# Twelve of the 31 taps of a depthwise convolution as diagonal matmuls on TensorE

## The diff under test

For prompt groups, taps 19 to 30 leave VectorE. G, the float32 input of the convolution, is split in GH (its bf16 copy, by ScalarE) and GL (the bf16 of the difference, by VectorE). For each tap and channel block, ScalarE scales a bf16 identity by the tap's weights, in a ring of six tiles, and TensorE multiplies it with GH and with GL, and adds up in one PSUM bank. VectorE adds that bank to its accumulator right after tap 0. VectorE's remaining taps are cut in two parts, 0 to 11 and 12 to 18. The sample group keeps all 31 taps on VectorE. The two buffers hb become one.

```diff
@@ -23,6 +23,7 @@
 EPS = 1e-6
 NCORES = 8
 RELAX_SAME_ENGINE_RAW = False
+NPE_CONV = 12
 ENG_LNAFF = "pool"
 ENG_CONVC = "pool"
 
@@ -235,6 +236,7 @@
         RW = sb(es, "RW", [128, 32768], BF16)
         ident = sb(es, "ident", [128, 128], F32)
         ones_bf = sb(es, "ones_bf", [128, 128], BF16)
+        identb = sb(es, "identb", [128, 128], BF16)
         ones32 = sb(es, "ones32", [128, 128], F32)
         mhalf = sb(es, "mhalf", [128, 512], F32)
         cA = sb(es, "cA", [128, 128], F32)
@@ -296,6 +298,7 @@
                                              compare_op=ALU.not_equal, fill=1.0, base=0, channel_multiplier=1),
            reads=["ident"], writes=["ident"])
         op("pool", lambda h: h.memset(ones_bf[:], 1.0), writes=["ones_bf"])
+        op("act", lambda h: h.activation(out=identb[:], in_=ident[:], func=AF.Copy), reads=["ident"], writes=["identb"])
         op("pool", lambda h: h.memset(ones32[:], 1.0), writes=["ones32"])
         op("pool", lambda h: h.memset(mhalf[:], -0.5), writes=["mhalf"])
 
@@ -379,7 +382,12 @@
 
                 NM = 256
                 NPOOL = 0
-                hb = [sb(sm, "hb%d" % i, [128, 8, NM], BF16) for i in range(2)]
+                hb1 = sb(sm, "hb", [128, 8, NM], BF16)
+                hb = [hb1, hb1]
+                GH = sb(sm, "GH", [128, 2, 30 + NM], BF16)
+                GL = sb(sm, "GL", [128, 2, 30 + NM], BF16)
+                NDG = 6
+                dgr = [sb(sm, "dg%d" % i, [128, 128], BF16) for i in range(NDG)]
                 sq = sb(sm, "sq", [128, 8, NM], BF16)
                 uT = sb(sm, "uT", [128, 4, NM], BF16)
                 cat = [sb(sm, "cat%d" % i, [128, 8, NM], BF16) for i in range(2)]
@@ -525,6 +533,8 @@
                         func=AF.Copy), writes=[("ps", b), "CXS"])
 
                 op("pool", lambda h: h.memset(G[0][:, :, 0:30], 0.0), writes=[("G", 0)])
+                op("pool", lambda h: h.memset(GH[:, :, 0:30], 0.0), writes=["GH"])
+                op("pool", lambda h: h.memset(GL[:, :, 0:30], 0.0), writes=["GL"])
                 op("pool", lambda h: h.memset(CX[0][:, :, 0:2], 0.0), writes=[("CX", 0)])
 
                 groups = [(g * NM, NM, "p") for g in range(TP // NM)] + [(TP, TS, "s")]
@@ -535,7 +545,7 @@
                     t0, n, kind = groups[gi]
                     par = gi % 2
                     samp = kind == "s"
-                    d = dict(t0=t0, n=n, samp=samp, par=par, h=hb[par], hk=("hb", par), cat=cat[par], ck=("cat", par))
+                    d = dict(t0=t0, n=n, samp=samp, par=par, h=hb[par], hk=("hb", 0), cat=cat[par], ck=("cat", par))
                     if samp:
                         d["a3"] = lambda ap: ap.rearrange("p (q t) -> p q t", q=NQ)
                         d["gdst"] = lambda c: GS[:, c, :, 30:38]
@@ -652,6 +662,11 @@
                     Gc, Gp = d["G"], GI[gi - 1]["G"]
                     op("act", lambda h: h.activation(out=Gc[:, :, 0:30], in_=Gp[:, :, NM:NM + 30], func=AF.Copy),
                        reads=[GI[gi - 1]["Gk"]], writes=[d["Gk"]])
+                    if NPE_CONV > 0:
+                        op("act", lambda h: h.activation(out=GH[:, :, 0:30], in_=GH[:, :, NM:NM + 30], func=AF.Copy),
+                           reads=["GH"], writes=["GH"])
+                        op("act", lambda h: h.activation(out=GL[:, :, 0:30], in_=GL[:, :, NM:NM + 30], func=AF.Copy),
+                           reads=["GL"], writes=["GL"])
 
                 def st_PCa(gi):
                     d = GI[gi]
@@ -709,6 +724,13 @@
                            reads=[sgk], writes=[("ps", ba), Gk])
                         TR(sgk)
                     fw.release(ba)
+                    if NPE_CONV > 0 and not d["samp"]:
+                        Gc = d["G"]
+                        op("act", lambda h: h.activation(out=GH[:, :, 30:30 + n], in_=Gc[:, :, 30:30 + n], func=AF.Copy),
+                           reads=[Gk], writes=["GH"])
+                        op("dve", lambda h: h.tensor_tensor(out=GL[:, :, 30:30 + n], in0=Gc[:, :, 30:30 + n], in1=GH[:, :, 30:30 + n],
+                                                            op=ALU.subtract),
+                           reads=[Gk, "GH"], writes=["GL"])
 
                 def v4(ap):
                     return ap.rearrange("p (b h d) -> p b h d", b=4, h=2)
@@ -812,28 +834,60 @@
                             op("pool", lambda h, c=c: h.tensor_tensor(out=sqb[:, c, :n], in0=sqb[:, c, :n], in1=ptp[:, :n], op=ALU.add),
                                reads=[ptk, ("sqb", c)], writes=[("sqb", c)])
 
+                def conv_split(gi):
+                    d = GI[gi]
+                    KD = 31 - NPOOL
+                    if NPE_CONV > 0 and not d["samp"]:
+                        KD = 31 - NPE_CONV
+                    return KD, max(1, (KD * 2) // 3)
+
+                def st_CBpe(gi):
+                    d = GI[gi]
+                    if NPE_CONV == 0 or d["samp"]:
+                        return
+                    n = d["n"]
+                    bcv = fw.nextbank(hold=True)
+                    d["cvb"] = bcv
+                    taps = list(range(31 - NPE_CONV, 31))
+                    for c in range(2):
+                        for j, k in enumerate(taps):
+                            state["dgi"] = state.get("dgi", 0) + 1
+                            di = state["dgi"] % NDG
+                            dg = dgr[di]
+                            op("act", lambda h, dg=dg, k=k, c=c: h.activation(out=dg[:], in_=identb[:], func=AF.Copy, scale=bcw(l, k, c)),
+                               reads=["identb", "cA"], writes=[("dg", di)])
+
+                            def f(h, dg=dg, k=k, c=c, j=j):
+                                h.matmul(ps[bcv][:, c * n:(c + 1) * n], lhsT=dg[:], rhs=GH[:, c, k:k + n], start=(j == 0), stop=False)
+                                return h.matmul(ps[bcv][:, c * n:(c + 1) * n], lhsT=dg[:], rhs=GL[:, c, k:k + n], start=False,
+                                                stop=(j == len(taps) - 1))
+                            op("pe", f, reads=[("dg", di), "GH", "GL"], writes=[("ps", bcv)])
+
+                def st_CBinit(gi):
+                    d = GI[gi]
+                    n, a3, Gk, gsrc = d["n"], d["a3"], d["Gk"], d["gsrc"]
+                    for c in range(2):
+                        op("dve", lambda h, c=c: h.tensor_scalar(out=a3(acc[:, c, :n]), in0=gsrc(c, 0), scalar1=bcw(l, 0, c),
+                                                                 scalar2=bcb(l, c), op0=ALU.mult, op1=ALU.add),
+                           reads=[Gk, "cA"], writes=[("acc", c)])
+                    if "cvb" in d:
+                        bcv = d["cvb"]
+                        op("dve", lambda h: h.tensor_tensor(out=acc[:, :, :n], in0=ps[bcv][:, 0:2 * n].rearrange("p (c t) -> p c t", c=2),
+                                                            in1=acc[:, :, :n], op=ALU.add),
+                           reads=[("acc", 0), ("acc", 1)], writes=[("ps", bcv), ("acc", 0), ("acc", 1)])
+                        fw.release(bcv)
+
                 def st_CBdve(gi, part, merge):
                     d = GI[gi]
                     n, a3, Gk, gsrc = d["n"], d["a3"], d["Gk"], d["gsrc"]
-                    KP = 31 - NPOOL
-                    K1 = 22
-                    ks = range(0, K1) if part == 0 else range(K1, KP)
+                    KD, K1 = conv_split(gi)
+                    ks = range(1, K1) if part == 0 else range(K1, KD)
                     for k in ks:
                         for c in range(2):
-                            if k == 0:
-                                op("dve", lambda h, c=c: h.tensor_scalar(out=a3(acc[:, c, :n]), in0=gsrc(c, 0), scalar1=bcw(l, 0, c),
-                                                                         scalar2=bcb(l, c), op0=ALU.mult, op1=ALU.add),
-                                   reads=[Gk, "cA"], writes=[("acc", c)])
-                            else:
-                                op("dve", lambda h, k=k, c=c: h.scalar_tensor_tensor(out=a3(acc[:, c, :n]), in0=gsrc(c, k),
-                                                                                    scalar=bcw(l, k, c), in1=a3(acc[:, c, :n]),
-                                                                                    op0=ALU.mult, op1=ALU.add),
-                                   reads=[Gk, "cA", ("acc", c)], writes=[("acc", c)])
-                    if merge and NPOOL > 0:
-                        for cc in range(2):
-                            op("dve", lambda h, cc=cc: h.tensor_tensor(out=acc[:, cc, :n], in0=acc[:, cc, :n], in1=sqb[:, cc, :n],
-                                                                      op=ALU.add),
-                               reads=[("acc", cc), ("sqb", cc)], writes=[("acc", cc)])
+                            op("dve", lambda h, k=k, c=c: h.scalar_tensor_tensor(out=a3(acc[:, c, :n]), in0=gsrc(c, k),
```

(8 more changed lines are left out.)

## The computation

```python
h = rmsnorm(x)
z = h @ w_in                                   # 1024 -> 2304, split in 7
u = gelu(za_u); v = layernorm(gelu(za_v))      # mixer A
ya = u * spatial(v)                            # tril(W_s) v + b in chunks of 128
glu = zb_a * sigmoid(zb_g)                     # mixer B
xb = concat([hist_b, glu], axis=1)
yb = causal_dwconv(xb, b_conv_w) + b_conv_b    # 31 taps, 256 channels
yb = silu(layernorm(yb))
yc = zc_b * causal_dwconv(concat([hist_c, zc_c * zc_x]), c_conv_w)   # mixer C, 3 taps
x = x + concat([ya, yb, yc]) @ w_out
x = x + square(relu(rmsnorm(x) @ w_ff1)) @ w_ff2
```

## Where the time went without the edit

| | us |
|---|---|
| time, median of 3 (lowest, highest) | 2170.52 (2167.27, 2292.06) |
| profiled execution | 2168.25, span of its slowest core 2166.6 |
| busy in the span: TensorE, VectorE | 1631.9 (75%), 1077.0 (50%) |
| busy in the span: ScalarE, GpSimd | 535.6 (25%), 628.2 (29%) |
| mixer stage of layer 1, 54 to 540: VectorE, TensorE busy | 378.5, 283.9 of 486 |
| one group, first conv part on VectorE, 44 operations | 244.63 to 262.07 |
| one group, second conv part on VectorE, 18 operations | 268.93 to 277.9 |
| one group, layer norm statistics on VectorE | 266.60 to 269.0 |
| ScalarE copy of 128x60 float32 in SBUF | 0.24 |
| VectorE addition of 128x512 from PSUM | 0.69 |

### Profiler output for the unedited kernel

The page is one execution under the profiler, slowest core; times in us unless marked ns, Lnnn a source line. Parts: engine busy times, 40 slices in busy tenths (PEclk is TensorE's granted clock), DMA queues, the critical chain, the costliest instruction groups (busy, mean ns, idle before and its releaser), DMA issues.

```text
span 2166.6 us, 29316 instructions; the slowest of 8 cores (2149.6 to 2166.6 us)
## 1 busy us (share of the span) xinstructions
PE 1631.9 (75%) x9622; PEld 1005.4 (46%) x9642; DVE 1077.0 (50%) x2226; ACT 535.6 (25%) x878; POOL 628.2 (29%) x887
## 2 busy tenths in 40 slices
PE   4266666663579999999927666676358999999985
PEld 3145445453335555555515445555224555555544
DVE  2049999998332112130406999999723312212036
ACT  2023333231341210203013332332144021121204
POOL 1122333221342432515022323222134152442400
PEclk8578877887689999999957777888678999999997
DMA  9400000000610503110440000000070040402004
GB/s 232 94 2 1 1 1 1 1 1 6 98 29 1 78 1 55 24 31 17 70 84 1 1 1 1 1 1 1 6 121 7 1 78 1 78 1 40 1 1 165
DMA packets 35015, 72.31 MB, mean 33 GB/s; under 512 B 3894, under 2 KB 9266, under 8 KB 34866
## 3 DMA queue, kind: packets, MB, share of 16 engines
q0 software_dynamic: 23040, 47.20, 13.4%
q1 hardware_dynamic: 11826, 23.24, 3.4%
HBM read 107.05 MB, written 10.55 MB: 54 GB/s over the span
## 4 chain that ended last, share of the span: by engine, by line
PE 61%; DVE 14%; issue 11%; ACT 6%; DMA 5%; POOL 2%; SPq 1%; DVEq 0%; ACTq 0%; POOLq 0%
PE ps L172 61%; DVE acc L172 5%; DVE hb L172 3%; ACT RW L172 2%; DVE vst L172 2%; ACT L172 1%; DMA RW<-w_in 1%; SPq L175 1%; DMA RW<-w_out 1%; ACT sq L172 1%; DVE xT L172 1%; DMA RW<-a_ws 1%; POOL gv L172 1%; DMA xst<-xin 1%; DVE cat L172 1%
## 5 line engine op out<-in xcount | busy, mean ns | idle before, releaser
L172 DVE TENSOR_TENSOR xT<-ps,xT 128x435 f32<-128x435 f32 (+3 forms) x392 | 243.3, 621 | 685.7 <-PE ps L172 678.1
L172 PE MATMUL ps<-h2T,RW 128*128 128x435 bf16 (+1 forms) x2560 | 487.5, 354 | 6.1 <-DVE h2T L172 6.1
L172 PE MATMUL ps<-ablk,RW 128*128 128x435 bf16 (+1 forms) x2560 | 474.4, 348 | 0.0
L172 DVE SCALAR_TENSOR_TENSOR acc<-G,cA,acc 128x256 f32<-128x256 f32 x960 | 409.9, 505 | 0.3 <-issue 0.3
L172 PEld LDWEIGHTS ps<-h2T,RW 128*128 128x128 bf16 x2560 | 254.4, 99 | 239.7 <-issue 24.0
L172 PEld LDWEIGHTS ps<-ablk,RW 128*128 128x128 bf16 x2560 | 250.5, 98 | 222.6
L172 ACT ACTIVATE RW<-ps 128x435 bf16<-128x435 f32 (+2 forms) x330 | 176.6, 535 | 694.6 <-PE ps L172 626.3
L172 POOL TENSOR_TENSOR ablk<-RW 128x435 bf16<-128x435 bf16 (+1 forms) x320 | 292.3, 925 | 155.9 <-ACT RW L172 155.5
L172 PE MATMUL ps<-hb,RW 128*128 128x256 bf16 (+1 forms) x2016 | 251.9, 292 | 50.8 <-DVE hb L172 23.5
L172 PEld LDWEIGHTS ps<-hb,RW 128*128 128x128 bf16 x2016 | 204.7, 107 | 101.2 <-issue 64.7
L175 POOL DMA_DIRECT2D RW<-w_ff x128 | 68.8, 542 | 496.5 <-PE ps L172 347.7
(11 more groups left out here) (113 smaller groups left out, 1120.4 us busy)
## 6 DMA issues: line engine op xcount, KB each, us to landing
RW<-w_ff POOLq DMA_DIRECT2D x128, 256.0 KB, 12.4
RW<-w_in POOLq DMA_DIRECT2D x16, 576.0 KB, 12.1
xst<-xin SPq DMA_DIRECT2D x17, 512.0 KB, 8.3
y<-ost SPq DMA_DIRECT2D x9, 512.0 KB, 3.5
RW<-w_out POOLq DMA_DIRECT2D x16, 256.0 KB, 20.3
y<-ostx SPq DMA_DIRECT2D x8, 512.0 KB, 4.6
RW<-a_ws SPq DMA_DIRECT2D x2, 512.0 KB, 5.7
RW<-scb SPq DMA_DIRECT2D x8, 120.0 KB, 2.0
```

Source lines behind the costliest of these rows:

```text
L172: ins = getattr(h, nm)(*a, **k)
```

## Forecast, written ahead of the run

VectorE bounds the mixer stage before; afterwards waits on ScalarE's and TensorE's order would set the cycle. Per layer 124, about 16 and about 5 us; two layers 290 us, so 2460 us, 2390 to 2530 for 8 in 10.

## Timing with the edit

The kernel now needs 12.0% more time.

| | before | after |
|---|---|---|
| time, median | 2167.97 us | 2426.45 us |
| ratio, 95% interval | | 1.1197 [1.1177, 1.1217] |
| span of the profiled core | 2166.6 us | 2425.4 us |
| busy: VectorE | 1077.0 us | 924.1 us |
| busy: TensorE | 1631.9 us | 1743.5 us |

The medians are over ten executions of each kernel; the ratio leaves out the few in which the cores of one die ran longer at a lower clock, as happens with either kernel. The kernel got 12% slower. VectorE lost 153 us of work and TensorE and ScalarE together gained 248 us. No engine is full in the mixer stage: TensorE, the busiest, works for 38.3 of the 66.8 us of a period.

A forecast was written before the change was run, and what follows sets the result against it.

The forecast's parts named there:

- VectorE would stop being the limit: Mixer stage: VectorE, busy 45.2 of 48.0 us, no longer bounds; otherwise 16 groups would save about 136 us.
- the bf16 copy would wait for the next norm: ScalarE's copy of G stands behind the next norm's square, logarithm and exponential; VectorE waits for it before continuing.
- the diagonals would hold up the projection: Diagonals issue behind the previous swish, their matmuls precede the next projection, which today starts 7 us before the swish ends.
- The sum: One mixer cycle from the swish's end at 293.1: 68.7 us against 48, 20.7 more.
- diagonals and their matmuls: Start of the cycle: 8.5 us, with ScalarE about 0.3 a diagonal and TensorE at half clock for 4 us.
- from its end to the exponential's: From the output projection's end to the norm's exponential's end: 18.1 us, read from 256.2 to 274.3 before.
- bf16 copy and subtraction: After the exponential, copy of G and residue subtraction: 1.4 us.
- 14 taps: Taps on VectorE after the layer norm's statistics: 7.0 us.
- what follows, to the swish's end: Rest of the cycle, as today from 277.9 to 293.1: 15.2 us.
- The six full periods: Six groups a layer, each 20.7 us longer, make 124 us.
- The first swish of the layer: First such group of a layer, without an output projection: about 16 us more.
- The ends: Ends of each layer: about 5 us more.
- The other outcome named: Norm's chain and projections run ahead so VectorE stays the limit: 2035 us; faster by over 2% has chance 0.06.

## Looking back

### Why the prediction was right

**The main cause.** Taps of the convolution that were moved from VectorE to TensorE brought with them two kinds of operation on ScalarE, the bf16 copy of the convolution's input and the scaling of the diagonals, each queued behind work it has nothing to do with, and the loop's period grew from 48.1 to between 64.4 and 69.8 us in the steps from the second prompt group on. With the bf16 copy of the convolution's input made by VectorE, the kernel took 2243 us in place of 2426. With the diagonals built once per layer and the copy left alone, 2306. With both, 2113. The two gains apart are 183 and 121 us, and both edits together gained 313, so they account for the 258 us lost and for more than that; all added matmuls were still in the fastest of these kernels. That the copy cost by its place and not by its work is shown, since the copy is still made. For the diagonals it is argued: building them once took away their place behind the swish and also 107 us of ScalarE's work, and no run tried the one without the other.

**That VectorE would stop being the limit: right.** Before, it was busy for 45.2 of a period's 48.0 us. After, 35.5 of 66.8. Its work went down by 9.7 us a period, where about 10 us of removed taps less 1.4 us for the subtraction and the addition had been forecast (the taps that stayed ran faster than reckoned, as told below), and its idle time grew by 28.5 us.

**That the bf16 copy would wait for the next norm: right.** The copy stood in ScalarE's program behind the gelus, the square, the logarithm and the exponential of the group after. Its input was ready at 302.9 us and it started at 319.6, and VectorE waited 17.4 us with the layer norm's statistics, the second part of the taps and the rest of its step behind it. The Trainium skill, page "PSUM — Partial Sum Buffer", section "Engine vs sequencer instructions", calls the queues of ScalarE, VectorE and GpSimd strict first in, first out, and says that matmuls start in program order. The trace agrees: the copy started 0.33 us after the exponential did, 16.7 us after its input was there, and the projection started at 284.92, right behind the last diagonal matmul at 284.81.

**That the diagonals would hold up the projection: right.** TensorE took up the next projection 6.9 us before the swish's end before, and 7.7 us after it afterwards, since the diagonals were scaled on ScalarE behind the swish and the projection stood behind their matmuls. Scaling 24 of them took ScalarE 7.9 us. With the diagonals prebuilt, VectorE's wait of 7.4 us for those matmuls was gone.

**The sum: near in total, with errors that offset each other.** The forecast added up one period from the swish's end. The periods of the first layer came in two lengths by turns; the table has one of each, measured from the swish's end at 277.23 and at 343.98, in us:

| term of a period | forecast | short | long |
|---|---|---|---|
| diagonals and their matmuls | 8.5 | 7.69 | 8.19 |
| projection | 8.9 | 8.73 | 8.73 |
| output projection | 7.2 | 6.99 | 6.99 |
| from its end to the exponential's | 18.1 | 19.04 | 21.53 |
| bf16 copy and subtraction | 1.4 | 1.23 | 1.22 |
| statistics | 2.4 | 2.30 | 2.30 |
| 14 taps | 7.0 | 5.54 | 5.54 |
| what follows, to the swish's end | 15.2 | 15.23 | 15.23 |
| sum | 68.7 | 66.75 | 69.73 |

The marks of the long period are these:

```profile
352.17 8.89 PE L173 MATMUL ps<-hb,RW 128*128 128x256 bf16 x80
360.90 7.15 PE L173 MATMUL ps<-cat,RW 128*128 128x256 bf16 x64
367.89 1.89 PE L173 MATMUL ps<-RW,hb 128*128 128x512 bf16 x8
...
389.00 0.42 ACT L173 ACTIVATE tr<-tr 128x256 f32<-128x256 f32 x1
```

The path of the sum was right. Its stretch to the exponential was too short, by 0.9 us in the one and by 3.4 in the other, and the taps were too long by 1.5: that the mean period came out within 1 us is in part luck.

**Where the 34 us between forecast (2460) and time (2426) lie.** The six full periods grew by 119.6 us in the first layer and by 116.9 in the second, forecast 124. The first swish of the layer came 10.6 us later in the first and 13.0 in the second, forecast 16. The ends, for which the forecast added 5 without naming a reason, grew by nothing: the step that projects the sample group took 41.65 us against 41.62. That is 130 us a layer in place of 145. In the periods, the taps were the term that was most too big: I had taken 0.50 us each from the run of 18 before. That run took 9.03 us while GpSimd was busy for 5.2 us, most of it with mixer C's convolution. In the changed kernel GpSimd had done that work while VectorE waited, and 14 taps took 5.62 us, 0.40 each. The kernel before had the same two rates in one period: 30 operations of its first part, with GpSimd idle for 29 us until 266.19, went at 0.40 too.

```profile
245.45 11.96 DVE L172 SCALAR_TENSOR_TENSOR acc<-G,cA,acc 128x256 f32<-128x256 f32 x30
...
266.19 0.48 POOL L172 TENSOR_SCALAR accC<-CX,cB 128x256 f32<-128x256 f32 x1 [29.31 <-DVE CX L172]
```

The Trainium skill, page "SBUF — State Buffer", section "Who interferes with whom", says that a VectorE instruction with two SBUF inputs contends with GpSimd instructions that read SBUF. The trace agrees in direction: such taps went at 0.40 us with GpSimd nearly idle and at 0.50 with it at work. No run here changed GpSimd's work alone.

**The other outcome named, that the norm's chain and the projections run far enough ahead for VectorE to stay the limit, with a chance of 6% for faster: it didn't happen in this kernel.** With both waits taken away the time was 2113 us, not the 2035 that had been forecast for VectorE as the limit. There, VectorE was busy for 35.5 and TensorE for 35.1 us of a period of 43.5: neither was the limit by itself, they handed over to each other. The diagonal matmuls sit in TensorE's part of that chain. That this is what keeps it from 2035 is argued from the timeline; no run tried fewer taps there. The gain of 57 us over the kernel before comes from the periods (44.3 us on average in the first layer against 47.9) and from the step behind them, which projects the sample group (33.2 us against 41.6). TensorE's granted clock was also higher in that kernel, 0.88 against 0.86 over the whole span; how much of the gain that is was not tried.

### What to carry to other kernels

Before work is moved to an engine with idle time, look for its place in that engine's program: list what stands ahead of it, when that ends, and who waits for the result. Here 1.2 us of copy and subtraction held VectorE for 17 us because the copy stood behind a norm. With the copy moved to another queue and the diagonals built ahead of the loop, the same moved taps turned a loss of 12% into a gain of 2.7%. A constant operand, such as a diagonal of weights, is built outside the loop if the space can be found; and a rate that is read while another engine runs should be taken for that overlap only (0.50 us a tap with GpSimd at work, 0.40 without, here).

### What the runs showed of the hardware

The periods of the changed kernel in the first layer came in two sizes, 66.8 and 69.7 us by turns. The windows of the kernel after show TensorE's granted clock (PEclk, the third number from the end) in a short period (the first two lines) and in the long one behind it (the other two), from the second v projection to the end of the norm's exponential in the short one, to the end of its matmuls in the long one:

```profile
304.70:308.35 3.65, 3.50 (x8) 0.98 (x8) 0.00 (x0) 0.00 (x1) 3.21 (x6) 0.53 0.00 0
308.35:319.70 11.35, 4.85 (x40) 3.69 (x40) 0.00 (x0) 5.69 (x8) 0.33 (x1) 0.95 0.01 1
...
371.95:375.36 3.41, 2.51 (x9) 0.78 (x10) 0.00 (x0) 0.60 (x1) 2.96 (x6) 0.67 0.00 0
375.36:387.20 11.84, 8.31 (x40) 5.13 (x40) 0.00 (x0) 2.99 (x3) 0.57 (x1) 0.64 0.00 0
```

A clock of 1.00 is TensorE's upper level, 2.4 GHz, at 0.50 the lower, 1.2 GHz. In both periods TensorE had just run 17.6 us of matmuls without a gap at 1.00 and then stood for 2.17 us for a gelu; in both the clock fell. The second v projection, whose 8 matmuls had taken 1.89 us for the first half of v, took 3.50 us in the short period and 2.51 in the long one. In the short one the clock was back at the upper level for the next matmuls, and 16 of them took 1.91 us; in the long one it stayed down for two sets, and each 16 took 3.57 us, twice 1.7 us more. Most of the 3.0 us between the two lengths lies there. The total clock of the profiled core was lower after (0.83 against 0.86) and, at 0.88, higher in the kernel with both waits removed.

The multiplication into hb (the RMSNorm's last step, on VectorE), eight operations of the same shape, took 6.67 us while GpSimd ran the layer norm's affine part (before and after alike), and 3.25 us in the first step, with GpSimd idle:

```profile
152.90 3.25 DVE L173 SCALAR_TENSOR_TENSOR hb<-xT,cB,tr 128x256 bf16<-128x256 f32 x8 [2.48 <-ACT tr L173]
```

This line is from the timeline of the kernel after. The kernel with the copy on VectorE and the diagonals built once got part of this back, at 5.25 us, with the multiplication starting 2.8 us after the layer norm's scaling on VectorE (272.3 to 275.1) in place of 0.5 (329.7 to 330.3); that this is the reason was not tried.
